# The end of a mixture-of-experts kernel: the four tiles' last sums spread over four engines

### Which function is being tuned?

```python
def rmsnorm(x, g):
    y = x * lax.rsqrt(jnp.mean(x * x, axis=-1, keepdims=True) + EPS)
    return y * g

def hier_moe(h, w_rg, w_re, w_e_in, w_e_out):
    ...
    weights = gp * ew                      # two weights for each row
    ...
    def body(acc, inp):                    # 32 experts
        wi, wo, ge = inp
        a, u = jnp.split(t @ wi, 2, axis=-1)
        return acc + ((jax.nn.silu(a) * u) @ wo) * ge[:, None], None
...
xn = x + gt_m * hier_moe(...)
return rmsnorm(xn, final_norm_g)
```

### What was edited?

All four reads of `x` are now issued ahead of the wait for the last scatter (before, two were; two stood between the reads of `y_dram`). The order of the tiles' gathers is 2, 1, 0, 3. Tile 2: ScalarE multiplies its two expert rows by their weights, GpSimd adds both to `x`, VectorE adds the last pair's part. Tile 3: TensorE sums x, the last pair's part and the two expert rows in PSUM, the last two with diagonal matrices that hold the weights, which GpSimd makes ahead of the loop. Tiles 1 and 0: VectorE weights and adds. Before, tile 0 was summed in PSUM (its rows scaled by ScalarE) and VectorE did tiles 1, 2 and 3. VectorE scales all four tiles after all sums.

```diff
--- before.py
+++ after.py
@@ -562,10 +562,10 @@
         mask = arow.rearrange("p a n -> p (a n)").rearrange("p (t x n) -> p t x n", t=NT, x=2)
         last_wt = picked.rearrange("p t n -> p (t n)")[:, 0:4 * NT].rearrange("p (t k x) -> p t k x", t=NT, k=2)
         last_in = picked.rearrange("p t n -> p (t n)")[:, 4 * NT:6 * NT].rearrange("p (t k) -> p t k", k=2)
-        READ = (1, 2, 0, 3)
-        END = (1, 2, 0, 3)
-        FOLDED = (0,)
-        MASKED = (1, 2, 3, 0)
+        POOLED, FOLDED = 2, 3
+        READ = (POOLED, 1, 0, FOLDED)
+        END = (1, POOLED, 0, FOLDED)
+        diag_w = pick.rearrange("p t k n -> p (t k n)").rearrange("p (k n) -> p k n", k=2)
 
         def end_banks(t):
             return (psv, psv, pss, pss)[t][:, 2 * (t % 2):2 * (t % 2) + 2, :]
@@ -1683,21 +1683,22 @@
                 pe.drain().then_inc(s["wout_used"], 1)
 
             pe.wait_ge(s["mask_kept"], rounds)
+
+            def end_products(t, left, rows_, start, stop):
+                for c in range(2):
+                    m = mm(end_banks(t)[:, c, :], left, rows_[:, c * 512:(c + 1) * 512], start=start, stop=stop)
+                return m
+
+            pe.wait_ge(s["ld_rowf"], 32)
+            end_products(FOLDED, ident, x3[:, FOLDED, :], True, False)
             pe.wait_ge(s["yb_ready"], rounds * NP)
-            for t in MASKED:
-                o = end_banks(t)
-                for c in range(2):
-                    m = mm(o[:, c, :], mask_t[:, t, :], yb[:, 1, c * 512:(c + 1) * 512], start=True,
-                           stop=t not in FOLDED)
-                if t in FOLDED:
-                    for n, rows_ in enumerate((x3[:, t, :], ygat[:, 0, t, :], ygat[:, 1, t, :])):
-                        if n:
-                            pe.wait_ge(s["x3_raw"], NT + n)
-                        else:
-                            pe.wait_ge(s["ld_tile", t], 96)
-                        for c in range(2):
-                            m = mm(o[:, c, :], ident, rows_[:, c * 512:(c + 1) * 512], start=False, stop=(n == 2))
-                m.then_inc(s["last_ready"], 1)
+            for t in END[:-1]:
+                end_products(t, mask_t[:, t, :], yb[:, 1, :], True, True).then_inc(s["last_ready"], 1)
+            end_products(FOLDED, mask_t[:, FOLDED, :], yb[:, 1, :], False, False)
+            pe.wait_ge(s["ld_tile", FOLDED], 80)
+            for k in range(2):
+                m = end_products(FOLDED, diag_w[:, k, :], ygat[:, k, FOLDED, :], False, k == 1)
+            m.then_inc(s["last_ready"], 1)
 
         @block.sync
         def _(sp):
@@ -1882,17 +1883,16 @@
 
             sp.wait_ge(s["win_used"], last_of(sp) * 4 + 3)
             def x3_again(t):
-                sp.dma_start(x3[:, t, :], x3_dram[t * P:(t + 1) * P, :]).then_inc(s["ld_tile", t], 16)
+                signal = s["ld_rowf"] if t == FOLDED else s["ld_tile", t]
+                sp.dma_start(x3[:, t, :], x3_dram[t * P:(t + 1) * P, :]).then_inc(signal, 16)
 
             load(rowf, a["final_norm_g_2"].rearrange("(a n) -> a n", a=1).partition_broadcast(P), "ld_rowf")
-            for t in READ[:2]:
+            for t in (FOLDED,) + READ[:-1]:
                 x3_again(t)
             for k in range(2):
 
                 sp.wait_ge(s[f"st_y{k}"], rounds * (NP // 2 * 16) + 16 * (1 - k))
             for t in READ:
-                if t in READ[2:]:
-                    x3_again(t)
                 for k in range(2):
                     sp.dma_start(ygat[:, k, t, :], y_dram[k * SEQ + t * P:k * SEQ + (t + 1) * P, :])\
                         .then_inc(s["ld_tile", t], 16)
@@ -2383,25 +2383,19 @@
             act.wait_ge(s["sil_ready"], rounds * NP)
             L.did(A(ss[:, 60:61], eps, ACT.Sqrt), s["sq_ready"])
 
-            def root_of(n):
-                t = END[n]
-                if t in FOLDED:
-                    act.wait_ge(s["last_ready"], MASKED.index(t) + 1)
+            act.wait_ge(s["ld_tile", POOLED], 96)
+            for k in range(2):
+                v = ygat[:, k, POOLED, :]
+                L.did(A(v, v, ACT.Copy, scale=ewt[:, POOLED, k:k + 1]), s["sq_ready"], [s["x3_raw"]])
+            for n, t in enumerate(END):
+                if t == FOLDED:
+                    act.wait_ge(s["last_ready"], NT)
                     x = end_banks(t).rearrange("p c n -> p (c n)")
                 else:
-                    act.wait_ge(s["x3_ready"], NT + n + 1 - sum(u in FOLDED for u in END[:n]))
+                    act.wait_ge(s["x3_ready"], NT + n + 1)
                     x = x3[:, t, :]
                 L.did(A(ygat[:, 0, t, :], x, ACT.Square, accum_out=ss[:, t:t + 1]), s["sq_ready"])
                 L.did(A(ss[:, t:t + 1], ss[:, t:t + 1], ACT.Sqrt, bias=eps, scale=1.0 / DM), s["rs_out"])
-
-            root_of(0)
-            for t in FOLDED:
-                act.wait_ge(s["ld_tile", t], 96)
-                for k in range(2):
-                    ins = A(ygat[:, k, t, :], ygat[:, k, t, :], ACT.Copy, scale=ewt[:, t, k:k + 1])
-                    L.did(ins, s["sq_ready"], [s["x3_raw"]])
-            for n in range(1, NT):
-                root_of(n)
 
         @block.gpsimd
         def _(pool):
@@ -2632,6 +2626,9 @@
             L.did(TT(last_in, last_in, ewt, ALU.mult))
             L.did(TT(last_wt, pick[:, :, :, NE - 2:NE], last_in.unsqueeze(3).broadcast_to([P, NT, 2, 2]), ALU.mult))
 
+            L.did(TT(diag_w, ident.unsqueeze(1).broadcast_to([P, 2, P]),
+                     ewt[:, FOLDED, :].unsqueeze(2).broadcast_to([P, 2, P]), ALU.mult))
+
             def per_slot_of(k, x, n):
 
                 return last_wt[:, :, k, x:x + n].unsqueeze(3).broadcast_to([P, NT, n, CAP])
@@ -2662,6 +2659,10 @@
             for k in range(2):
                 pool.wait_ge(s[f"xg_k{k}"], last * 16 + 32)
                 pool.wait_ge(s[f"st_y{k}"], last * 16 + (32 - 16 * k))
+            for k in range(2):
+                pool.wait_ge(s["x3_raw"], NT + k + 1)
+                L.did(TT(x3[:, POOLED, :], x3[:, POOLED, :], ygat[:, k, POOLED, :], ALU.add),
+                      s["scm_ready"] if k else None)
 
         @block.vector
         def _(dve):
@@ -3446,36 +3447,32 @@
                     vjob()
                 L.leave(0)
 
-            def weighted(n):
-                t = END[n]
+            def weighted(t):
                 dve.wait_ge(s["ld_tile", t], 96)
                 for k in range(2):
                     L.did(V.scalar_tensor_tensor(x3[:, t, :], ygat[:, k, t, :], ewt[:, t, k:k + 1], x3[:, t, :],
                                                  ALU.mult, ALU.add))
 
-            def add_last(n):
-                t = END[n]
-                dve.wait_ge(s["last_ready"], MASKED.index(t) + 1)
+            def add_last(t):
+                dve.wait_ge(s["last_ready"], END.index(t) + 1)
                 add(x3[:, t, :], x3[:, t, :], end_banks(t).rearrange("p c n -> p (c n)"), s["x3_ready"])
 
-            def scaled(n):
-                t = END[n]
-                x = end_banks(t).rearrange("p c n -> p (c n)") if t in FOLDED else x3[:, t, :]
+            def scaled(t):
+                x = end_banks(t).rearrange("p c n -> p (c n)") if t == FOLDED else x3[:, t, :]
                 r = ss[:, t:t + 1]
                 L.need(s["rs_out"])
                 L.did(V.reciprocal(r, r))
                 L.did(V.scalar_tensor_tensor(x3[:, t, :], x, r, rowf, ALU.mult, ALU.mult), s["out_ready"])
 
-            weighted(0)
-            add_last(0)
-            weighted(1)
-            add_last(1)
-            dve.wait_ge(s["ld_rowf"], 16)
-            scaled(0)
-            weighted(3)
-            add_last(3)
-            for n in range(1, NT):
-                scaled(n)
+            weighted(END[0])
+            add_last(END[0])
+            dve.wait_ge(s["scm_ready"], 5)
+            add_last(POOLED)
+            weighted(END[2])
+            add_last(END[2])
+            dve.wait_ge(s["ld_rowf"], 32)
+            for t in END:
+                scaled(t)
 
 
 _OUT = (1, SEQ, DM)
```

### What does the profiler show before the change?

The page is one execution under the profiler, slowest core; times in us unless marked ns, Lnnn a source line. Parts: engine busy times, 40 slices in busy tenths (PEclk is TensorE's granted clock), DMA queues, the critical chain, the costliest instruction groups (busy, mean ns, idle before and its releaser), DMA issues. The chain is left out here.

```text
span 1452.2 us, 21884 instructions
## 1 busy us (share of the span) xinstructions
PE 1385.5 (95%) x8426; PEld 954.0 (66%) x8426; DVE 712.9 (49%) x1259; ACT 392.1 (27%) x802; POOL 428.6 (30%) x321
## 2 busy tenths in 40 slices
PE   7999999999999989999999999999999989997886
PEld 5865556886454448877888878888877874332222
DVE  5262562124539987779543333551355463332225
ACT  3323564103343234332120022330354020000002
POOL 3411020720004617565373725133201013221110
PEclk9999999999999999999999999999999999999989
DMA  8225220122111213322514220232224868999996
GB/s 328 81 97 232 91 113 30 60 86 116 58 59 61 85 59 118 127 109 79 226 58 178 87 116 24 93 77 101 102 63 166 316 253 336 418 419 420 422 412 237
DMA packets 48438, 236.57 MB, mean 163 GB/s; under 512 B 12135, under 2 KB 13423, under 8 KB 27600
## 3 DMA queue, kind: packets, MB, share of 16 engines
q1 hardware_dynamic: 42720, 224.54, 39.8%
q0 software_dynamic: 5040, 8.27, 1.6%
q10 hardware_dynamic: 576, 2.36, 0.4%
HBM read 223.72 MB, written 21.51 MB: 169 GB/s over the span
## 5 line engine op out<-in xcount | busy, mean ns | idle before, releaser
L926 PE MATMUL psv<-arena 128*128 128x256 f32 x1648 | 361.1, 379 | 0.0
L926 PEld LDWEIGHTS psv<-arena 128*128 128x128 f32 x1648 | 313.0, 190 | 43.3 <-issue 1.0
L2694 DVE TENSOR_TENSOR arena<-arena,psv 128x512 f32<-128x512 f32 (+1 forms) x99 | 68.6, 693 | 275.1 <-PE psv L926 272.9
L888 PE MATMUL psv<-arena,wslot 128*128 128x512 f32 x384 | 170.7, 598 | 0.0
L1579 PE MATMUL pss<-arena 128*64 128x512 f32 x432 | 121.8, 634 | 15.6 <-DMA arena<-w_expert_in 14.9
L888 PEld LDWEIGHTS psv<-arena,wslot 128*128 128x128 f32 x384 | 71.2, 190 | 83.2 <-issue 82.9
L888 PE MATMUL pss<-arena 128*128 128x512 f32 (+1 forms) x256 | 106.1, 567 | 1.0 <-ACT arena L2057 1.0
L2926 DVE SCALAR_TENSOR_TENSOR arena<-psv,ccols,arena 128x510 f32<-128x510 f32 (+1 forms) x96 | 71.9, 749 | 50.0 <-ACT arena L2113 46.7
L926 PE MATMUL psv<-arena,wslot 128*128 128x256 f32 x384 | 86.3, 380 | 2.3 <-DVE arena L2694 1.3
L1579 PEld LDWEIGHTS pss<-arena 128*64 128x64 f32 x432 | 38.1, 145 | 70.7 <-issue 70.6
L1922 ACT ACTIVATE arena<-pss 128x512 f32<-128x512 f32 (+2 forms) x89 | 51.5, 579 | 112.8 <-PE pss L888 55.3
(11 more groups left out here) (425 smaller groups left out, 2070.5 us busy)
## 6 DMA issues: line engine op xcount, KB each, us to landing
wslot<-w_blocks SPq DMA_DIRECT2D x56, 1024.0 KB, 5.1
arena<-w_blocks SPq DMA_DIRECT2D x30, 1024.0 KB, 5.6
arena<-w_expert_out SPq DMA_DIRECT2D x29, 1024.0 KB, 25.2
arena<-w_expert_in SPq DMA_DIRECT2D x28, 1024.0 KB, 26.3
arena<-w_expert_in SPq DMA_DIRECT2D x28, 512.0 KB, 7.7
arena<-w_expert_in SPq DMA_DIRECT2D x6, 2048.0 KB, 24.6
y_dram<-arow SPq DMA_DIRECT2D x1, 4096.0 KB
arena<-c_pool SPq DMA_DIRECT2D x4, 1024.0 KB, 9.3
```

What stands on the lines that cost most here:

```text
L888: m = mm(o, l, r, start=(n == 0), stop=(n == len(pairs) - 1))
L926: m = mm(o[:, j * HALF_T:(j + 1) * HALF_T], l[:, c, j * P:(j + 1) * P], r[:, c, :], start=new and j == 0 and c == 0, stop=j == 1 and c == ...
L2694: L.did(V.tensor_tensor(o, x, y, ALU.add), *sig)
```

### How long did it take before?

| what | value |
|---|---|
| median of 3 runs | 1451.22 us (1451.13 to 1451.55) |
| the profiled execution, its span | 1452.2 us |
| last scatter issued by GpSimd (the chain gives its DMA 6.67 us) | 1417.91 us |
| reads of `y_dram` start to be issued | 1424.60 us |
| four reads of `y_dram`, then x, two, x, two; the last issued | 1429.09 us and after |
| first store of an output tile issued | 1439.91 us |
| last piece of the chain on VectorE ends | 1449.20 us |

### What was expected?

The end was taken as bound by full DMA engines, then VectorE; after the change, by VectorE's own work. 3.3 - 0.9 - 0.3 - 0.6 = 1.5 us, from 1451.2 to 1449.7; predicted 1449.5 us, range 1447.4 to 1452.0.

### Faster or slower?

About level: a run takes 0.14% more time than it did.

| what | before | changed |
|---|---|---|
| median, 20 runs each, same chip | 1451.87 us (1449.68 to 1453.08) | 1453.76 us (1452.68 to 1454.81) |
| ratio, 95% interval | | 1.0014 [1.0008, 1.0020] |
| the profiled execution, its span | 1452.2 us | 1451.3 us |

The changed kernel is slower by 0.14%, about 2 us. The two spans cannot show it: the first profile of the kernel before is of a long execution (the device's time of a profiled execution exceeds its span by about 2 us, and a span of 1452.2 us thus answers to a time near 1454), and the one after is of an ordinary one.

A forecast was written before the change was run, and what follows sets the result against it.

The forecast's parts named there:

- GpSimd's adds end about when VectorE asks for them; I allow 0.3 us: Tile 2's two GpSimd adds, 2.45 us each after ScalarE's first scaling, end about when VectorE needs them; 0.3 us lost.
- VectorE starts 0.9 us later: At VectorE's first weighting: tile 1 is now read second, so VectorE starts later and gives back 0.9 us.
- The landing it forecast, 1431.8 us: Tile 1's rows: four reads of 0.52 MB at 402 GB/s, started as before, land near 1431.8 us.
- The DMA engines have room for the moved reads, busy only 12% from 1420 to 1425: Ahead of the stretch behind the last scatter, engines have room for two moved reads, 1.05 MB, 2.6 us at 402 GB/s.
- 0.6 us for slower scatters: The two moved reads share the DMA engines with the last scatters, which may land later; 0.6 us allowed.
- The prediction's way to the slower side: Extra megabyte queued at 1410 us delays the last two scatters 2.6 us each; time 1454.3 us; chance of slower 0.07.
- VectorE's work of 15.0 us: VectorE's work at the end: two weightings 5.2, three adds 3.7 and four scalings 6.1 us, together 15.0 us.
- the 3.3 of the prediction: Gain from VectorE's work at the end falling from 18.34 to 15.0 us: 3.3 us, before part goes back.
- VectorE did set the end: After the change, VectorE's own work of 15.0 us, not the landing of the last rows, sets the end.
- tile 3's rows left the path: The last rows land near 1438 us; TensorE's tile 3 is done before VectorE has scaled three tiles.
- the products with the diagonals: TensorE's products with the diagonals for tile 3, and the making of the diagonals, lie off the path.
- the last store: The last store follows VectorE's end and takes 3.0 us to the end of the span.

The follow-up runs named there:

- the changed kernel's second profile: The changed kernel, unchanged, timed and profiled again beside the kernel before on the same chip: 1453.89 us, ratio 1.0014 [1.0005, 1.0023].

### Why was the prediction wrong?

It forecast 1449.5 us, a gain of 1.7 us on the 1451.2 it started from (its sum gives 1449.7); the changed kernel took 1453.76 us where the kernel before took 1451.87.

**The main cause.** The change takes work from VectorE, which sets the end, but pays for it twice: VectorE starts later and is slowed. In a typical pair of executions (1451.83 and 1453.63 us, near the medians; spans 1449.6 and 1451.4) VectorE's first weighting of a tile starts at 1427.82 us before and at 1431.37 us after, 3.55 us later; that weighting takes 2.60 us before and 4.86 after, 2.26 us more; the rest of its work to the end is 3.98 us shorter (16.08 us became 12.10). 3.55 + 2.26 - 3.98 = 1.83 us, what VectorE ends later (1448.33 against 1446.50 us) and, within 0.1 us, what the runs measured (1.89). By experiment: with GpSimd's two adds cut to one column the changed kernel took 1452.15 us and the weighting was back at 2.61 us; with the two moved reads of x cut to 16 rows it took 1452.33 us; with both cut 1450.31 us, where the kernel before beside it took 1451.65. With both cut the later start is still there in the main: VectorE starts at 1430.35 us. So of its 3.55 us, 1.02 went with the moved reads, and 2.53 stayed with the order in which the tiles are read.

**"GpSimd's adds end about when VectorE asks for them; I allow 0.3 us": this step failed.** The prediction looked for a wait. The two adds took 4.93 us together, as it had sized them, and VectorE never waited for their result. The cost, 2.26 us, came while both were busy: two VectorE instructions of 1.30 us took 1.92 and 2.90 us beside GpSimd's two adds, and 2.61 us together once the adds were one column long. The two engines' instructions take turns in the timeline of the changed kernel's second profile:

```profile
1430.22 1.99 POOL L2664 TENSOR_TENSOR arena<-arena 128x1024 f32<-128x1024 f32 x1 [14.78 <-ACTq L240]
...
1431.37 1.92 DVE L3453 SCALAR_TENSOR_TENSOR arena<-arena 128x1024 f32<-128x1024 f32 x1 [4.29 <-DMA arena<-y_dram]
...
1432.29 2.86 POOL L2664 TENSOR_TENSOR arena<-arena 128x1024 f32<-128x1024 f32 x1
...
1433.33 2.90 DVE L3453 SCALAR_TENSOR_TENSOR arena<-arena 128x1024 f32<-128x1024 f32 x1
```

GpSimd's first add ends at 1432.21, VectorE's first instruction 1.08 us later at 1433.29; GpSimd's second, begun in between, ends at 1435.15, 1.86 us after that; VectorE's second ends 1.08 us later again, at 1436.23. Each seems to do its work only when the other's instruction has ended. With the reads of x cut VectorE met less of the adds, and the pattern held: its first instruction, begun 0.23 us ahead of the end of GpSimd's first, took 1.32 us, and its second, behind the whole of GpSimd's second, 2.90 again. The Trainium skill, "SBUF — State Buffer", section "SBUF: two separate sides", says that VectorE and GpSimd share a pair of ports under an exclusive lock, which a VectorE instruction with two SBUF inputs takes against a GpSimd instruction that reads SBUF, for the whole of the instruction; by that rule the weightings, with two SBUF inputs, are blocked by the adds and block them. The trace agrees, but for the first 0.2 us of an instruction, which seem not to be blocked: VectorE's instructions end 1.08 us after GpSimd's, and alone they take 1.30.

**"VectorE starts 0.9 us later": this step failed by its size.** It started 3.55 us later. The larger part, 2.53 us, is the order of the reads: in the kernel before tile 1 was read first and its rows were there when VectorE was free; now tile 2's rows land first and tile 1's 2.5 us behind them (1428.85 and 1431.37 us), and VectorE, free since 1427.08, idles 4.29 us. No run reads tile 1 first with all else as changed, so that share is read from the traces and not tested by itself. The other part, 1.02 us, is the next step. The landing it forecast, 1431.8 us, was nearly the one measured, and that was luck. It lay 7.2 us behind the first read of the experts' rows at 1424.60 us; 5.2 us of that are the four reads at 402 GB/s, and for the other 2.0 the prediction gave no row. In the typical pair these reads were asked for about 3 us earlier (1421.94 us before, 1421.43 after), and tile 1's rows took 9.94 us from there. And the profile it started from hid what the change would cost: it was of a long execution, in which VectorE came to its first weighting only at 1430.86 us, against 1427.82 in a typical one, and in which the reads of x had landed (1424.4 us) by the time the experts' rows were asked for.

**"The DMA engines have room for the moved reads, busy only 12% from 1420 to 1425": this step failed.** The share of 0.12 was that of the long execution. In the typical pair the same stretch has, before and after (us, busy time by engine, PEclk, share of the DMA engines, GB/s):

```profile
1420.00:1425.00 5.00, 3.06 (x16) 1.10 (x14) 0.42 (x1) 2.25 (x4) 0.00 (x0) 1.00 0.47 156
...
1420.00:1425.00 5.00, 3.06 (x16) 1.23 (x16) 0.76 (x2) 2.25 (x4) 0.00 (x0) 1.00 0.65 241
```

And the share is a mean over 16 engines, while a read has landed only when its last part has: four reads of x ahead had landed at 1426.2 us, two at 1424.1, with engines idle for part of that time. With the two moved reads cut to 16 rows, tile 2's rows landed 1.2 us earlier and the kernel took 1452.33 us, 1.4 us under the changed kernel's 1453.76 (1.2 us, each against the kernel before beside it). Which engine is late, the trace does not show; that it is an unevenly filled one is argued, not shown. The Trainium skill, "DMA: Bandwidth & Descriptors", section "Queues, rings and completion order", says that the queue has one ring on each of the 16 engines, and that each engine takes the descriptors, the pieces of a transfer, in ring order; by that rule reads asked for later wait behind x on every engine that still has some of it. The trace agrees as far as the landings go: the four reads of x land in the order of their issue, and tile 2's rows behind them.

**"0.6 us for slower scatters": not seen.** In the typical pair the last scatter took 7.05 us before and 6.96 us after; in the first pair 6.67 and 7.08, a difference like that between the two profiles of the kernel before. The prediction's way to the slower side, two scatters held up by 2.6 us each and a time of 1454.3 us, comes within 0.6 us of the measured time, but by luck: the last scatter was issued no later after the change (1414.45 us against 1414.88), and the rows read behind x were held up, not the scatters.

**What held.** VectorE's work of 15.0 us was sized right: it took 14.7 us where nothing slowed it (1430.35 to 1445.05 with both costs cut). Against 18.68 us in the typical execution before (1427.82 to 1446.50) that saves 3.98 us, more than the 3.3 of the prediction. VectorE did set the end, tile 3's rows left the path, the products with the diagonals were never waited for, and the last store took about 3 us more as before.

### What carries over to other kernels?

Work moved from VectorE to GpSimd was no gain here, since GpSimd's instructions fell beside VectorE's critical ones, both with their inputs in SBUF: with the moved sum given back to VectorE, in a gap where it idled for rows, the changed kernel took 1452.02 us in place of 1453.76. Ask of every offloaded instruction beside what it will run, and not only when it will be done. A low mean share of the DMA engines is no proof of room, since a transfer has landed only when its last part has. The traces suggest reading that tile first which the limiting engine needs first; no run tried it. Take the profile from an execution that is typical in time: a long one can hide a wait that the typical one will have.

### What did the runs show of the hardware that was not expected?

- Two VectorE instructions and two GpSimd adds of 128x1024 f32 in SBUF, begun beside one another, took turns: 1.30 became 1.92 and 2.90 us on VectorE, and on GpSimd the first took 1.99 and the second 2.86 us. The adds with one input in PSUM that came right behind took 1.22 us; GpSimd was done by then, so they tell nothing of this.
- In the changed kernel's second profile the DMA engines' share was 0.64 in the microsecond from 1419 us on, and the last read of x, issued at 1409.9, landed only 6 us behind that, at 1426.2 us.
- The changed kernel's times spread less than those of the kernel before (1452.68 to 1454.81 us against 1449.68 to 1453.08): in the two profiles of each, the variation of the loop reaches the end in the kernel before (VectorE ends at 1449.20 and 1446.50 us) and is absorbed in the wait for rows in the changed one (1448.28 and 1448.33). That this holds for the other executions is not shown.
